# Expert loop of a mixture-of-experts layer: the down weights' transfer is issued ahead of the gate and up weights'

**Trace summary.** How to read it: one execution, slowest core, us unless ns; L and a number is a source line. 1 busy time by engine, 2 the same in 40 slices (tenths; PEclk the granted TensorE clock), 3 DMA queues, 4 the chain that set the end, 5 groups by cost and what they waited for, 6 DMA issues and landing times.

```text
span 1592.1 us, 26951 instructions
## 1 busy us (share of the span) xinstructions
PE 1469.1 (92%) x9518; PEld 1271.9 (80%) x9519; DVE 922.5 (58%) x1845; ACT 559.3 (35%) x908; POOL 549.2 (34%) x325
## 2 busy tenths in 40 slices
PE   4999999999999998689999999999999999999960
PEld 3777777888887876479999888988888999999950
DVE  6537853222124565875566777777776666665637
ACT  4427642111114021013434443444444334343425
POOL 2981140000000534123344555555555422222224
PEclk9999999999999999799999999999999999999985
DMA  8230011111115122658999999999999999999964
GB/s 291 93 106 28 27 34 41 41 52 54 40 53 199 53 80 75 240 203 258 294 255 319 311 312 312 305 322 325 319 304 314 363 369 371 378 368 382 368 183 197
DMA packets 111805, 343.76 MB, mean 216 GB/s; under 512 B 9857, under 2 KB 49311, under 8 KB 95351
## 3 DMA queue, kind: packets, MB, share of 16 engines
q1 hardware_dynamic: 87703, 261.50, 43.5%
q0 software_dynamic: 24032, 81.32, 20.4%
HBM read 286.94 MB, written 55.31 MB: 215 GB/s over the span
## 4 chain that ended last, share of the span: by engine, by line
PE 81%; DVE 9%; DMA 5%; ACT 3%; issue 1%; SPq 0%; POOLq 0%; DVEq 0%; ACTq 0%
PE bank L1008 30%; PE bank L752 22%; PE bank L1048 10%; PE bank L908 5%; PE bank L1044 4%; DMA W<-in_w_exp_up_dram 4%; PE bank L996 3%; PE bank L794 3%; PE bank L991 1%; ACT S_sb L1149 1%; DVE S_sb L1451 1%; DMA acc_rows<-ysb,sidx 1%; DVE small L1454 1%; PE bank L950 1%; PE bank L1000 1%
## 5 line engine op out<-in xcount | busy, mean ns | idle before, releaser
L1008 PE MATMUL bank<-xgT,W 128*128 128x148 f32 (+2 forms) x4096 | 515.6, 287 | 3.0 <-DMA W<-in_w_exp_up_dram 1.5
L1008 PEld LDWEIGHTS bank<-xgT,W 128*128 128x128 f32 x4096 | 503.5, 191 | 3.7 <-issue 3.4
L686 POOL DMA_INDIRECT acc_rows<-ysb,sidx x100 | 208.5, 2085 | 448.8 <-DVE ysb L1776 200.9
L752 PE MATMUL bank<-XT,u_hi 128*128 128x512 f32 x768 | 240.0, 394 | 6.5 <-DVE XT L1392 3.8
L1811 DVE TENSOR_TENSOR wd_lo<-W,wd_hi 128x2048 fp32r<-128x2048 f32 x64 | 145.5, 2273 | 54.0 <-ACT wd_hi L1274 54.0
L752 PEld LDWEIGHTS bank<-XT,u_hi 128*128 128x128 f32 x768 | 145.7, 190 | 38.0 <-DVE XT L1392 4.7
L1274 ACT ACTIVATE wd_hi<-W 128x2048 fp32r<-128x2048 f32 x64 | 122.3, 1911 | 91.9 <-DMA W<-in_w_exp_down_dram 79.6
L1387 DVE TENSOR_TENSOR u_lo<-u_raw,u_hi 128x1024 fp32r<-128x1024 f32 x38 | 55.0, 1454 | 168.8 <-ACT u_hi L1112 168.7
L663 POOL DMA_INDIRECT xg<-x_rows,gidx x77 | 123.7, 1607 | 78.4 <-DVE gidx L1657 54.2
L752 PE MATMUL bank<-XT,u_lo 128*128 128x512 f32 x384 | 150.8, 393 | 0.0
L621 POOL TENSOR_TENSOR xh<-xh,g1b 128x1024 f32<-128x1024 f32 x8 | 21.0, 2631 | 332.4 <-DVE xh L1381 332.4
(11 more groups left out here) (306 smaller groups left out, 2367.3 us busy)
## 6 DMA issues: line engine op xcount, KB each, us to landing
W<-in_w_exp_gate_dram SPq DMA_DIRECT2D x64, 1024.0 KB, 8.0
W<-in_w_exp_up_dram SPq DMA_DIRECT2D x64, 1024.0 KB, 10.6
W<-in_w_exp_down_dram SPq DMA_DIRECT2D x64, 1024.0 KB, 13.4
u_raw<-in_w_in_dram SPq DMA_DIRECT2D x26, 512.0 KB, 4.1
xin<-in_x_dram SPq DMA_DIRECT2D x8, 512.0 KB, 3.8
x_part<-in_x_dram SPq DMA_DIRECT2D x8, 512.0 KB, 9.5
x_rows<-x_part POOLq DMA_DIRECT2D x8, 512.0 KB, 3.3
xh<-x_rows SPq DMA_DIRECT2D x8, 512.0 KB, 11.3
```

Source lines behind the costliest of these rows:

```text
L686: gp.indirect_dma_start(out=acc_dram[:, :], out_offset=bass.IndirectOffsetOnAxis(ap=sidx[j][0:size, c:c + 1], axis=0), in_=ysb[j % 2][0:si ...
L752: last = mm(out, (hi, lo)[a][:, cols_of(k)], rhs_of(k, b), start=i + q == 0, stop=i == len(chunks) - 1 and q == 2)
L1008: last = mm(bank[3 + q][:, f * SLOTS:f * SLOTS + slots], W[j][:, q * 2048 + c * FF + f * P:q * 2048 + c * FF + (f + 1) * P], xgT[j][:, c, ...
```

**Timings so far.**

| what | value |
| --- | --- |
| time, median of 3 | 1595.59 us (1595.55 to 1597.63) |
| profiled execution, its own time | 1593.86 us |
| its span | 1592.1 us |
| TensorE matmuls busy | 1469.1 us, 92% |
| VectorE / ScalarE / GpSimd busy | 58% / 35% / 34% |
| hardware queue (weights among it) | 261.50 MB, 43.5% of 16 engines' span |
| software queue (gathers and scatters) | 81.32 MB, 20.4% |
| mean DMA rate over the span | 216 GB/s |

**Reference program.**

```python
def _swiglu(x, wg, wu, wd):
    return jnp.dot(jax.nn.silu(jnp.dot(x, wg)) * jnp.dot(x, wu), wd)
...
    def expert_block(acc, blk):
        tok_b, gate_b, e = blk
        xb = x_pad[tok_b]
        yb = _swiglu(xb, w_eg[e], w_eu[e], w_ed[e]) * gate_b[:, None].astype(xb.dtype)
        return acc.at[tok_b].add(yb), None
```

**Modification.** In each step of the loop that feeds the weight queue, the wait for `wd_split` and the down weights' transfer move ahead of the wait for `gu_ready` and the two transfers of gate and up. Waits, sizes and buffers are the same.

```diff
                     e = sp.value_load(etab[0:1, bass.ds(it * 2 + (j + 2), 1)], min_val=0, max_val=NE - 1)
                     w = W[j]
+                    sp.wait_ge(wd_split, it * 2 + (j + 1))
+                    sp.dma_start(w[:, 4096:6144].rearrange("p (o c d) -> p o c d", o=1, c=NF),
+                                 wd_e[bass.ds(e, 1)].rearrange("e p c d -> p e c d")).then_inc(wd_loaded[j], 16)
                     sp.wait_ge(gu_ready, it * 2 + (j + 1))
                     sp.dma_start(w[:, 0:2048].rearrange("p (o c f) -> p o c f", o=1, c=ND),
                                  wg_e[bass.ds(e, 1)].rearrange("e p c f -> p e c f")).then_inc(gu_loaded[j], 16)
                     sp.dma_start(w[:, 2048:4096].rearrange("p (o c f) -> p o c f", o=1, c=ND),
                                  wu_e[bass.ds(e, 1)].rearrange("e p c f -> p e c f")).then_inc(gu_loaded[j], 16)
-                    sp.wait_ge(wd_split, it * 2 + (j + 1))
-                    sp.dma_start(w[:, 4096:6144].rearrange("p (o c d) -> p o c d", o=1, c=NF),
-                                 wd_e[bass.ds(e, 1)].rearrange("e p c d -> p e c d")).then_inc(wd_loaded[j], 16)
```

**Effect.** The kernel needs nearly the same time, 0.18% more.

| | before | after |
| --- | --- | --- |
| time, median of 16 runs each | 1596.32 us | 1599.40 us |
| ratio | | 1.0018, 95% interval 1.0011 to 1.0026 |
| profiled span | 1592.1 us | 1597.4 us |
| start to the first gate/up | 695.69 us | 698.02 us |
| first gate/up to the first short one | 523.60 us | 523.65 us |

What follows compares the result with a forecast made beforehand. TensorE was taken to set the pace mid-loop, nearly tied with the weight queue in the short part. 3.7 us less 0.2 slack and 0.4 earlier start gave 3.1; 1595.6 + 3.1 = 1598.7 us, 8 in 10 between 1595.0 and 1603.0.

Steps and rivals of the forecast that it cites:

- queue and TensorE nearly tie: Last part, short experts: a step takes TensorE about 11.1 us, and its 4.13 MB at 372 GB/s need 11.1 us too.
- the down weights' condition: Short step: the split wait would be met at 1383.4, before the gate's end at about 1384.8, so gate and up aren't issued later.
- the megabyte costs 3.7 us of queue time: Weight queue: 1 MB more ahead of gate and up costs what separates up from down landing, 17.6 - 13.9 = 3.7 us.
- the cost is paid once: Short part: after one stall the same bytes flow at the same rate, no queue runs dry, and the stall isn't repeated.
- 0.2 us of slack: Short step: up weights landed at 1388.72 and their matmuls began at 1388.95, taken as 0.2 us of room.
- a single stall of about 3.5 us: TensorE's wait for up weights: 3.7 us for the megabyte less 0.2 us of slack leaves about 3.5 us.
- 0.4 us for an earlier start: Start of the short part: work that starts earlier was to take 0.4 us off the stall, leaving 3.1 us.
- the relief of ScalarE and VectorE: Expert loop: ScalarE no longer waiting for down weights (3.36 us in one step) lies off the path and gains nothing.

**Why the prediction was right, and where a step of it was off.**

The prediction said: slower, by 3.1 us. The medians are 3.1 us apart (1596.32 and 1599.40), and the ratio of 1.0018 makes it 2.9 us, 1.8 to 4.2 by its interval. That the first of these meets the forecast to a tenth is luck: single executions of the unchanged kernel lie between 1594.83 and 1598.28 us, and two terms of the sum were off, as below. The direction and the main mechanism were right. Of the chances given, 0.48 for slower and 0.42 for a change within 0.2%, the measured 0.18% falls under the second by a hair, as does the forecast itself (0.19%); the interval reaches to 0.26%.

The main cause is the position in a full queue. In the part with short experts the weight queue, with gathers and scatters beside it, has as much to move as TensorE's step of 11.08 us gives it time for: before, the room between the landing of the up weights and their matmuls shrank from 8.8 us at the first short gate/up to none at the ninth, and from there on the start of every sixth or so was late by 0.4 us or more. Putting the 1 MB of down weights ahead of the gate and up weights (the pair) makes TensorE wait 4.1 us for the up weights there instead of 1.5, and this part takes 306.92 us instead of 304.15. With half of the up weights left out, so that the queue has room (331 and 334 GB/s), the old order took 301.10 us there and the new one 301.09.

- That queue and TensorE nearly tie was worked out as 4.13 MB a step at 372 GB/s, 11.1 us. That sum shows nothing by itself, as the 372 GB/s are the same bytes divided by the same 230 us. Nor does it show in how busy the DMA engines are: their share was 1.03 there and still 1.01 with half of the up weights left out, at 331 GB/s. What shows the full queue is that up weights landed too late again and again, and that with those bytes left out no step was late: all 26 took 11.07 to 11.10 us.
- That the down weights' condition (the old ones in the buffer are split into high and low parts, so the buffer is free) is met ahead of the gate's, so that the pair isn't issued later: right in most of the short part, where down goes out at 1389.08 and gate at 1390.37 in one step. In its first two steps the split and the gate/up matmuls end together (1241.92 and 1241.95 in the second), and the pair goes out some 0.5 us later than before, behind the issue of down. In the long and middle experts the split often ends after the gate/up matmuls, and gate and up do go out later, by some 0.5 us (in one middle step of before the split ends at 1018.18 and gate/up at about 1017.7). It costs nothing there (523.60 against 523.65 us), and with both waits put ahead but the transfers in the old order the short part took 304.26 us and the whole kernel measured 1.0004 (0.9994 to 1.0013).
- That the megabyte costs 3.7 us of queue time: right in size. Where the order was switched late, with the queue full, by using the new order in the last 12 steps of the weight loop only, the first affected step was 3.8 us longer than its floor.
- The Trainium skill, page "DMA: Bandwidth & Descriptors", section "Queues, rings and completion order", says that each DMA engine takes the descriptors of one ring in the order in which they were put there, though completion isn't strictly in that order. The trace agrees as far as position goes: down landed 17.6 us after issue as the last of three and 9.1 us as the first.
- That the cost is paid once, and not in every step: right. The last eighteen steps took 201.8 us before and 201.7 after, and used in 12 of 62 steps only, the new order cost no less than in all (1.0022 against 1.0018).
- That there are 0.2 us of slack, read from up weights that landed at 1388.72 and matmuls that began at 1388.95: misread. That start was itself 0.4 us late, and at all late starts, in either order, 0.2 us lie between the landing and the matmuls (1257.92 and 1258.15 in the change), so it is no room but the time from the landing to the start. The real room changes along the part: before, the up weights landed 4.8 us ahead of the third short gate/up, 1.5 us ahead of the eighth and no longer in time for the ninth.
- That it comes as a single stall of about 3.5 us, less 0.4 us for an earlier start: this step was off in form and a little in size. The change meets the limit at the fourth short gate/up, where before still had 3.8 us of room, and pays 1.4 us there and 0.3 us at the next. At the ninth and tenth it pays 1.7 and 0.3 us. These four make 3.7 us. Before paid 0.1, 0.7 and 0.3 us, 1.1 in all, at its ninth to eleventh, and the change is spared these; behind them the two are late by about the same, 2.1 and 1.9 us. So in place of 0.2 us of slack and 0.4 us for an earlier start, which had no source, stands about 1.1 us of lateness that before had anyway; by the total of 2.8 us it is 0.9 (3.7 - 2.8). That split is read from one profile of each kernel.
- That the relief of ScalarE and VectorE is worth nothing: right. ScalarE's waits for down weights, 79.6 us in the short part before, are gone, and its waits for TensorE's gate/up rise from 57.4 to 139.5 us.
- Open: with down first but issued only after both waits, the time was that of the change (1.0019, 1.0009 to 1.0029), yet the single profile had 305.34 us in the short part, not 306.9. Position gives at least 1.2 of the 2.8 us by that profile, and 1.4 to 4.6 us by the times; whether the early issue has a share is not told apart. Likewise half a megabyte ahead cost 1.1 us by profile (1.0005, 0.9995 to 1.0015), which fits a cost by bytes without proving it.

**What to carry to other kernels.**

When one queue feeds the engine that sets the pace, and it is full up to the moment of need, order its transfers by whose consumer starts first, and not by which wait is the largest in the profile: the largest wait may be that of an engine with slack (here 79.6 us of ScalarE's, which bought nothing, against 1.5 us of TensorE's). In this kernel moving a megabyte ahead of the tight transfer cost about its own transfer time in waiting, 3.7 to 3.8 us, once for the whole stretch and not per step, and it was paid where the room had run out. Whether the order matters can be tested by taking some bytes out of the queue in both orders: if the two become equal, it was the backlog. The time between a landing and the start of its consumer is room only if it is longer than at a start that was late.

**What was not expected.**

- A stall has a second price. After TensorE had waited 3.7 us (in the kernel that switched order for the last 12 steps) the granted clock was 0.50, the 1.2 GHz level (it fell during the wait), and the 64 gate/up matmuls behind the wait took 9.88 us instead of 7.38. After the stalls of 1.3 and 1.5 us in the change itself they took 7.38 us and the clock stayed at 1.00. The Trainium skill, page "TensorE: Matmul & The Clock Gate", section "HAM oscillation — how this bites in real kernels", tells of waits for DMA that put the engine back to its lower clock; this run agrees. So the same megabyte put ahead late cost more than put ahead from the start: 4.3 against 2.8 us.
- The clock also differs from one execution to the next, at a place that the change doesn't touch. Ahead of the first expert TensorE waits 3.1 to 3.2 us in all eight profiles, and the granted clock falls to 0.50. In six of them it is back at 1.00 after some 3 us. In the other two it stayed low for some 6.7 us and fell again for 3 us before the second expert, and from the first gate/up to the first short one they took 526.7 us and not 523.6. Windows view, first of before, then of one of the two, which had half of the up weights left out and the new order:

```profile
698.00:703.00 5.00, 5.00 (x34) 5.00 (x34) 4.67 (x11) 1.62 (x1) 3.35 (x5) 0.95 0.50 158
```

```profile
698.00:703.00 5.00, 5.00 (x20) 5.00 (x20) 2.89 (x10) 1.91 (x1) 1.60 (x5) 0.51 0.75 229
```

The order can't be its cause, as the weights of the first two experts are issued ahead of the loop. These 3.1 us are as large as the whole effect of the change, and the time ahead of the experts varies by 4 us beside them (695.3 to 699.4 us), so whole times of single executions decide nothing here. They don't make the measured difference either: the mean granted clock is 0.9714 in the 16 executions of the change and 0.9713 in 31 of before.
- A longer stall leaves the loop in a better state. Behind those 6.3 us none of 10 steps took more than 11.10 us, while in before and in the change one step in four to six took about 11.5 us. That is a reading of one profile.
- A busy share near 1 isn't a full queue. From 1250 to 1480 us the DMA share was 1.03 in before, at 372 GB/s and with late starts, and 1.01 with half of the up weights left out, at 331 GB/s and with none.
- The DMA rate, all queues together, isn't even within a step: from 1285 to 1325 us, in slices of 1 us, it swings between 233 and 463 GB/s in before and between 270 and 442 where it swings least (both waits ahead, old order), with means of 365 to 370 in every kernel that moves all the weights. So what a given megabyte costs depends on where in the step it falls. At the fourth short expert of before 5.6 us lie between the landings of up and down, against 3.7 us by the medians.
